# Wider projections and larger expert-weight transfers in a one-core hybrid trunk (Mamba-2, RG-LRU, cross-attention, mixture of experts)

**Trace summary.** One profiled execution on the slowest core, in us unless ns is written; L12 is line 12 of the kernel. 1 busy time (PEld: TensorE's weight loads), 2 busy tenths in 40 slices (PEclk: granted clock), 3 DMA queues, 4 the chain that ended last, 5 costly groups with the idle time before them and its releaser, 6 DMA issues.

```text
span 1358.6 us, 16804 instructions
## 1 busy us (share of the span) xinstructions
PE 1204.8 (89%) x6542; PEld 650.2 (48%) x6542; DVE 396.9 (29%) x728; ACT 243.3 (18%) x371; POOL 236.2 (17%) x126
## 2 busy tenths in 40 slices
PE   5979769998989999999988988898998889898896
PEld 5978768898973343333423233232323233232323
DVE  2838997552341221111211011021111112111102
ACT  4466243345430000000000000000000000000001
POOL 6648655485420000000000000000000000000000
PEclk9989889998989998999999999999999999999999
DMA  7434433344698999999999999999999999999996
GB/s 222 155 94 153 126 123 98 122 158 151 223 361 333 385 413 419 417 416 420 414 423 414 420 416 417 418 415 422 414 422 414 419 418 416 420 415 422 414 420 239
DMA packets 121031, 454.55 MB, mean 335 GB/s; under 512 B 8728, under 2 KB 53984, under 8 KB 88224
## 3 DMA queue, kind: packets, MB, share of 16 engines
q1 hardware_dynamic: 118592, 451.01, 83.6%
q0 software_dynamic: 656, 1.85, 0.6%
q10 hardware_dynamic: 1744, 1.14, 0.3%
HBM read 452.92 MB, written 1.05 MB: 334 GB/s over the span
## 4 chain that ended last, share of the span: by engine, by line
PE 44%; DMA 20%; SPq 18%; DVE 13%; issue 3%; ACT 2%; POOL 1%; DVEq 0%; POOLq 0%; ACTq 0%
SPq L353 17%; PE misc L1107 16%; DMA ring<-in_w_down_dram 14%; PE misc L1160 8%; DMA ring<-in_w_gate_up_dram 6%; PE wide L834 5%; DVE xbc L1326 5%; PE wide L808 4%; PE misc L1079 2%; PE wide L1086 2%; DVE kT L1362 2%; DVE scratch L1414 1%; PE misc L1095 1%; PE wide L820 1%; DVE scratch L1595 1%
## 5 line engine op out<-in xcount | busy, mean ns | idle before, releaser
L1107 PE MATMUL misc<-ring,scratch 128*64 128x512 f32 x1984 | 452.5, 600 | 30.7 <-DMA ring<-in_w_gate_up_dram 29.9
L1107 PEld LDWEIGHTS misc<-ring,scratch 128*64 128x64 f32 x1984 | 131.6, 137 | 333.6 <-issue 229.3
L1160 PE MATMUL misc<-ring,scratch 128*64 128x512 f32 x1024 | 228.3, 595 | 28.0 <-DMA ring<-in_w_down_dram 17.0
L467 POOL TENSOR_TENSOR w_lo<-ring,w_hi 128x1024 fp32r<-128x1024 f32 x88 | 223.1, 2555 | 139.5 <-ACT w_hi L557 139.2
L1578 DVE TENSOR_SCALAR scratch<-misc 128x512 f32<-128x512 f32 x32 | 22.1, 692 | 519.1 <-PE misc L1107 519.1
L1160 PEld LDWEIGHTS misc<-ring,scratch 128*64 128x64 f32 x1024 | 74.8, 137 | 171.2 <-issue 156.4
L557 ACT ACTIVATE w_hi<-ring 128x1024 fp32r<-128x1024 f32 x88 | 92.2, 1054 | 110.3 <-PE wide L808 55.5
L808 PE MATMUL wide<-aT_hi,w_hi 128*128 128x256 f32 x384 | 82.9, 299 | 18.3 <-ACT w_hi L557 17.5
L808 PE MATMUL wide<-aT_lo,w_hi 128*128 128x256 f32 x384 | 81.4, 295 | 0.0
L1079 PE MATMUL misc<-scratch,xn 128*128 128x128 f32 x544 | 67.1, 283 | 12.7 <-DVE scratch L1579 10.4
L1595 DVE COPY scratch<-misc 128x512 f32<-128x512 f32 x16 | 11.1, 692 | 223.4 <-PE misc L1160 223.4
(11 more groups left out here) (285 smaller groups left out, 1027.8 us busy)
## 6 DMA issues: line engine op xcount, KB each, us to landing
ring<-in_w_gate_up_dram SPq DMA_DIRECT2D x248, 1024.0 KB, 20.8
ring<-in_w_down_dram SPq DMA_DIRECT2D x128, 1024.0 KB, 18.8
ring<-in_w_in_dram SPq DMA_DIRECT2D x20, 1024.0 KB, 5.3
ring<-in_w_kv_dram SPq DMA_DIRECT2D x8, 1024.0 KB, 5.3
ring<-in_w_out_dram SPq DMA_DIRECT2D x8, 1024.0 KB, 5.0
ring<-in_w_q_dram SPq DMA_DIRECT2D x4, 1024.0 KB, 5.0
ring<-in_w_o_dram SPq DMA_DIRECT2D x4, 1024.0 KB, 5.0
xbc<-in_w_gate_up_dram SPq DMA_DIRECT2D x4, 1024.0 KB, 13.0
```

What stands on the lines that cost most here:

```text
L467: pool.tensor_tensor(w_lo[:, n % UNITS, :, :], slot_view(slot)[:, KH * half:KH * (half + 1), :], w_hi[:, n % UNITS, :, :], ALU.subtract).t ...
L1107: last = pe.matmul(ps[SLOTS * half:SLOTS * (half + 1), n * BANK:(n + 1) * BANK], xsel[:, k, SLOTS * b:SLOTS * (b + 1)], weights(p, chunk)[ ...
L1160: last = pe.matmul(pair_ps[0][SLOTS * b:SLOTS * (b + 1), n * BANK:(n + 1) * BANK], actT[:, b, f % 4, SLOTS * (f // 4):SLOTS * (f // 4 + 1) ...
```

**Starting point.**

| | before |
|---|---|
| median of 3 runs | 1359.59 us |
| time of the profiled execution | 1360.36 us |
| span of the profiled execution | 1358.6 us |
| TensorE busy | 1204.8 us (89%) |
| HBM bytes read | 452.92 MB (334 GB/s over the span) |
| chain that ended last | PE 44%, DMA 20%, SyncE's queue 18%, DVE 13% |
| gate/up transfers into the ring | 248 of 1024 KB, 20.8 us from issue to landing (median) |
| down transfers into the ring | 128 of 1024 KB, 18.8 us |

**Task.**

```python
h = x
h = h + hybrid_mixer(rmsnorm(h, norm_mix), w_in, ..., w_out)              # w_in 1024 x 5136, w_out 2048 x 1024
h = h + memory_cross_attention(rmsnorm(h, norm_xattn), rmsnorm(mem, norm_mem), w_q, w_kv, w_o)
h = h + moe_ffn(rmsnorm(h, norm_moe), w_router, b_router, w_gate_up, b_gate_up, w_down, b_down)
out = rmsnorm(h, norm_final)

# moe_ffn: each token goes to the top 4 of 32 experts; for the rows xb of one expert e
gu = xb @ w_gate_up[e] + b_gate_up[e]                                     # 1024 x 2048 weights
g_ = minimum(gu[..., ::2], 7.0)
u_ = clip(gu[..., 1::2], -7.0, 7.0)
act = (u_ + 1.0) * (g_ * sigmoid(1.702 * g_))
y = act @ w_down[e] + b_down[e]                                           # 1024 x 1024 weights
```

**Modification.** Three things change. The projections whose rows are tokens (the v half of `w_kv`, `w_out`, `w_o`) use matmuls of 512 columns in place of 256: a chunk is now 512 input rows by 512 columns. A down chunk gives each partition two adjacent rows of the weights, 8 KB contiguous, where it had two rows 128 apart. Gate/up weights come in transfers of 2 MB that fill two neighbouring slots, with two adjacent rows (16 KB contiguous) for each partition. The order of rows over partitions that this gives is matched by stride-2 reads of the tokens and activations, by a reordered gain and router weight. `kT` and `v` become one tensor, which with `xbc` holds the four extra slots; `h` is no longer one of them.

```diff
-        kT = sb("kT", [P, KT, S])
-        v = sb("v", [P, T, D])
+        vk = sb("vk", [P, 2, SLOT])
+        kT = vk[:, 1, :].rearrange("p (k s) -> p k s", k=KT)
+        v = vk[:, 0, :].rearrange("p (t d) -> p t d", t=T)
...
+        xT = scratch[:, 4352:6400].rearrange("p (k s) -> p k s", k=KT)
...
-        extra = [v[:, :, :].rearrange("p t d -> p (t d)"), xbc[:, 0:8, :].rearrange("p k s -> p (k s)"),
-                 xbc[:, 8:16, :].rearrange("p k s -> p (k s)"), h[:, :, :].rearrange("p t d -> p (t d)")]
+        extra_pair = [xbc[:, :, :].rearrange("p k s -> p (k s)"), vk[:, :, :].rearrange("p a s -> p (a s)")]
+        extra = [extra_pair[n // 2][:, n % 2 * SLOT:(n % 2 + 1) * SLOT] for n in range(4)]
...
+            if n >= 2 * UP_CHUNKS:
+                pe.wait_ge(down_landed[slot_of(n)], p * 16 + 16)
+            elif n % 2 == 0:
+                at = extra_of(p, n)
+                if at is not None:
+                    pe.wait_ge(extra_landed[at // 2], 16 * (p + 1))
+                else:
+                    pe.wait_ge(up_landed[slot_of(n) // 2], up_fills(p, n) * 16)
...
-        up_v = w_gate_up[0].rearrange("e (k p) n -> e k p n", p=P)
-        down_v = w_down[0].rearrange("e (c k p) n -> e c p k n", k=2, p=P)
+        HALF_COLS = D // 2
+
+        def rows_chunk(w, n):
+
+            return w[:, KH * (n % 2):KH * (n % 2 + 1), n // 2 * HALF_COLS:(n // 2 + 1) * HALF_COLS]
+        up_v = w_gate_up[0].rearrange("e (c p k) n -> e c p (k n)", k=2, p=P)
+        down_v = w_down[0].rearrange("e (c p k) n -> e c p (k n)", k=2, p=P)
...
-            rest_of_dense = ([w_kv_v[:, :, n * CHUNK_COLS:(n + 1) * CHUNK_COLS] for n in range(KV_CHUNKS)]
-                             + [w_out_v[half, :, :, n * CHUNK_COLS:(n + 1) * CHUNK_COLS]
-                                for half in (1, 0) for n in range(4)]
+            rest_of_dense = ([w_kv_v[:, :, n * CHUNK_COLS:(n + 1) * CHUNK_COLS] for n in range(4)]
+                             + [rows_chunk(w_kv_v[:, :, D:2 * D], n) for n in range(4)]
+                             + [rows_chunk(w_out_v[half], n) for half in (1, 0) for n in range(4)]
                              + [w_q_v[:, :, n * CHUNK_COLS:(n + 1) * CHUNK_COLS] for n in range(Q_CHUNKS)]
-                             + [w_o_v[:, :, n * CHUNK_COLS:(n + 1) * CHUNK_COLS] for n in range(O_CHUNKS)])
+                             + [rows_chunk(w_o_v, n) for n in range(O_CHUNKS)])
...
+            def up_pair(experts, n, dst, landed):
+
+                src = up_v[bass.ds(experts[n // UP_CHUNKS], 1), n % UP_CHUNKS // 2].rearrange("e p n -> p (e n)")
                 sp_.dma_start(dst, src).then_inc(landed, 16)
 
-            def ring_chunk(experts, n):
-                expert_chunk(experts, n, ring[:, slot_of(n), :], ring_landed[slot_of(n)])
+            def ring_up(experts, n):
+                slot = slot_of(n)
+                up_pair(experts, n, ring[:, slot:slot + 2, :].rearrange("p a n -> p (a n)"), up_landed[slot // 2])
+
+            def ring_down(experts, n):
+                e, c = experts[n % 2], (n - 2 * UP_CHUNKS) // 2
+                src = down_v[bass.ds(e, 1), c].rearrange("e p n -> p (e n)")
+                sp_.dma_start(ring[:, slot_of(n), :], src).then_inc(down_landed[slot_of(n)], 16)
...
-            for n in (10, 11, 8, 9):
-                ring_chunk((0, 1), n)
+            for n in (10, 8):
+                ring_up((0, 1), n)
             sp_.wait_ge(chunk_used, O0 + 1)
-            for n in range(3):
-                expert_chunk((0, 1), RING + n, extra[n], extra_landed[n])
-            for n in range(DENSE_RING):
-                staged(DENSE + n)
-                ring_chunk((0, 1), (DENSE + n) % DENSE_RING)
+            for n in range(2):
+                up_pair((0, 1), RING + 2 * n, extra_pair[n], extra_landed[n])
+            staged(DENSE + 2)
+            ring_up((0, 1), 0)
             sp_.wait_ge(chunk_used, DENSE)
-            for n in range(DENSE_RING, 8):
-                ring_chunk((0, 1), n)
-            sp_.wait_ge(misc_filled, MISC_AT["norm3_0"] + 1)
-            expert_chunk((0, 1), RING + 3, extra[3], extra_landed[3])
-            for n in range(len(extra)):
-                used(sp_, 0, n)
-                ring_chunk((2, 3), n)
-            for n in range(RING + len(extra), PAIR_CHUNKS):
+            for n in (2, 4, 6):
+                ring_up((0, 1), n)
+
+            for n in (0, 2):
+                used(sp_, 0, n + 1)
+                ring_up((2, 3), n)
+            for n in range(2 * UP_CHUNKS, PAIR_CHUNKS):
                 used(sp_, 0, n - RING)
-                ring_chunk((0, 1), n)
+                ring_down((0, 1), n)
...
+                for n in range(start, 2 * UP_CHUNKS, 2):
+                    used(sp_, p - 1, n + 1 + RING) if n < RING else used(sp_, p, n + 1 - RING)
+                    ring_up(experts, n)
+                for n in range(2 * UP_CHUNKS, PAIR_CHUNKS):
+                    used(sp_, p, n - RING)
+                    ring_down(experts, n)
...
+            pool.dma_start(gain_moe[:, :].rearrange("p (c k) -> p c k", k=2),
+                           norm_moe[0].rearrange("(c p k) -> p c k", k=2, p=P)).then_inc(raw_landed, 16)
...
+                elif q % 2 == 0:
+                    make_hi(2 * (KV0 + q) + 6)
...
+            def every_other(rows_of, t, k):
+
+                return rows_of[:, t, :].rearrange("s (c p k) -> s c k p", k=2, p=P)[:, k // 2, k % 2, :]
...
-            def project_rows(c, src, n, first_half, last_half, needs=None):
-
-
-                def product(k, w, acts, first, last_pass):
-                    at = n % 2 * CHUNK_COLS
-                    for t in range(T):
-                        last = pe.matmul(wide[:, 2 * t + n // 2, at:at + CHUNK_COLS], acts[:, k, t * P:(t + 1) * P], w,
-                                         start=(first_half and n % 2 == 0 and first and k == 0),
-                                         stop=(last_half and last_pass and k == KT - 1), skip_group_check=True)
-                    return last
-
-                for half in range(2):
-                    split_product(c, half, src, product, needs)
+            def project_rows(c, src, n, banks, first_half, last_half, needs=None):
+
+
                 for half in range(2):
+                    u = 2 * c + half
+                    if needs:
+                        pe.wait_ge(misc_freed["dve"], frees("dve", needs[n % 2]))
+                    hi, lo = (w[:, u % UNITS, :, :].rearrange("p k s -> p (k s)").rearrange("p (k s) -> p k s", k=2)
+                              for w in (w_hi, w_lo))
+                    pe.wait_ge(hi_made, u + 1)
+                    for kk in range(2):
+                        k = KH * (n % 2) + 2 * half + kk
+                        for acts in src:
+                            for t in range(T):
+                                pe.matmul(wide[:, banks[t], :], acts[:, k, t * P:(t + 1) * P], hi[:, kk, :],
+                                          start=(first_half and k == 0 and acts is src[0]), stop=False,
+                                          skip_group_check=True)
+                    pe.wait_ge(lo_made, u + 1)
+                    for kk in range(2):
+                        k = KH * (n % 2) + 2 * half + kk
+                        for t in range(T):
+                            last = pe.matmul(wide[:, banks[t], :], src[0][:, k, t * P:(t + 1) * P], lo[:, kk, :],
+                                             start=False, stop=(last_half and k == KT - 1), skip_group_check=True)
+                    last.then_inc(half_used if half == 0 else chunk_used, 1)
...
-                        last = pe.matmul(pair_ps[1][:, k * P:(k + 1) * P], xn[:, t, k * P:(k + 1) * P],
+                        last = pe.matmul(pair_ps[1][:, k * P:(k + 1) * P], every_other(xn, t, k),
                                          pick[:, t, :], start=(t == 0), stop=(t == T - 1))
...
+                turns = act_sb[:, b, :].rearrange("s (c p k) -> s c k p", k=2, p=P)
                 for j in range(4):
-                    last = pe.transpose(pair_ps[0][:, j * P:(j + 1) * P], act_sb[:, b, j * P:(j + 1) * P], ident[:, :])
+                    last = pe.transpose(pair_ps[0][:, j * P:(j + 1) * P], turns[:, j // 2, j % 2, :], ident[:, :])
```

More of the change, by code:

```diff
@@ L51 @@
 LCW, SCW, SCB, LCB, BA = 0, 32, 96, 112, 120
-BX, LAM, SNORM, NMIX, NX, NMEM, NMOE = 128, 136, 144, 152, 160, 168, 176
-PAR = 184
+BX, LAM, SNORM, NMIX, NX, NMEM = 128, 136, 144, 152, 160, 168
+PAR = 176
 MISC_USES = ([("params", "dve")]
@@ L151, in hybrid_trunk_kernel @@
         half_mask = sb("half_mask", [P, P])
+        gain_moe = sb("gain_moe", [P, KT])
         hot = sb("hot", [P, EXPERTS + SPILLS + 2])
@@ L163, in hybrid_trunk_kernel @@
         xr, ab = xbc[:, 0:8, :], xbc[:, 8:16, :]
-        xT = kT
         xdt = ring[:, 11, :].rearrange("p (t c) -> p t c", t=T)
@@ L206, in hybrid_trunk_kernel @@
         router_landed, gain_landed = sem("router_landed"), sem("gain_landed")
```

(99 more changed lines are left out.)

**Predicted.** The weight stream was taken to bound the expert part, over two thirds of the span. 1359.6 - 19 (stream) - 2 (projections) + 2 (slots) = 1340.6; predicted 1341 us, 8 times in 10 between 1331 and 1352, 0.88 faster.

**Outcome.** Faster: a run takes 1.2% less time than it did.

The changed kernel takes a median of 1342.97 us in four runs (1342.61 to 1344.07), against 1359.6 us; the ratio is 0.9878, with a 95% interval of 0.9866 to 0.9891. That is 16.6 us less. The profiled execution took 1343.19 us, with a span of 1341.3 us.

The account below looks back on a forecast made before the run.

Parts of the forecast that it names:

- The price of a packet: Expert weight stream: each packet costs some 9.7 ns beside its bytes, so 16 KB takes 610 ns, 430 GB/s.
- The 8 KB down rows: Expert part: the 134.2 MB of down weights rise from 410 to 423 GB/s, 327 to 317 us.
- The 16 KB gate/up rows: Expert part: the 268.4 MB of gate/up weights rise from 423 to 430 GB/s, 634.5 to 624 us.
- The 512-column projections: Row projections: 0.022 us saved per matmul pair, about 2 us over w_out and 1 over w_o; taken as 2 us.
- The coarser slots: Gate/up slots freed and landed in twos: refilling starts one chunk (1.7 us) later, last pair later; adds 2 us.
- The way to the other side: Expert part: waiting for 2 MB costs each of 16 pairs 2.5 us, 40 us, ending near 1380 us; slower 0.08.
- The stride-2 reads: Expert part: the stride-2 reads of xn and act_sb fall into TensorE's slack, adding no time.

**Why the prediction was right.**

**The main cause.** The kernel became 16.6 us faster chiefly because its expert weights, a stream that bounds two thirds of the span, now come in larger packets. From 480 to 1320 us the queues moved 350.86 MB before and 357.56 MB after, 417.7 and 425.7 GB/s. For the 402.7 MB of expert weights that is 964 us against 946 us. In the two profiled executions, whose spans differ by 17.3 us, the stream ended 17.7 us earlier (about 1324.1 us for 1341.8), and what stands behind it took 16.8 us before and 17.2 us after. The rate followed the packets' size and not the number of transfers: with all weights in 8 KB packets it was 421.7 GB/s, whether gate/up came in transfers of 1 MB or of 2 MB; with 16 KB gate/up packets it was 425.7 GB/s in 2 MB transfers and 424.8 GB/s in 1 MB transfers to the even and the odd partitions, and the two kernels took 1343.68 and 1343.13 us on one chip. (Which partitions a transfer goes to can change the rate far more, as the last section shows, but the change leaves that as it was.) In all these kernels a packet is one contiguous stretch of a weight row or of two adjacent ones, so the runs don't separate the size of a packet from the length of the stretch that is read.

**The price of a packet.** The prediction read from the swing of the rate (410 GB/s while down passes, 423 while gate/up does) that a packet costs 9.7 ns beside its bytes, and extended that to 16 KB: 610 ns, 430 GB/s. The runs bear the rule out, with the rates a little lower. A third of the bytes are down. From 417.7 and 421.7 GB/s over the mix, down in 4 KB packets ran at 1 / (3/417.7 - 2/421.7) = 410 GB/s, which over 16 engines is 159.9 ns a packet; 8 KB takes 310.8 ns. The difference, 150.9 ns, is 4 KB of bytes, and leaves 9.0 ns. That rule gives 612.6 ns for 16 KB. Measured, 16 KB ran at 1 / (1.5/425.7 - 0.5/421.7) = 428 GB/s, or 613 ns. The single packets recorded in the traces from 560 to 1300 us, whose times overlap a little, give the same picture: a mean of 163.5 ns for 4 KB, 313.8 for 8 KB and 614.7 for 16 KB (614.2 with the split into even and odd partitions), so 150 ns for the second 4 KB and 301 ns for the next 8 KB. The packets come to 410, 422 and 428 GB/s at 4, 8 and 16 KB, each step half of the one before, and without the 9.0 ns the same rule gives 434 GB/s. The Trainium skill, in "DMA: Bandwidth & Descriptors", section "Where 436 GB/s comes from", puts the ceiling of the on-chip memory's 16 ports at 435.2 GB/s. The traces agree with it as a ceiling: none of these rates is above it.

**The 8 KB down rows.** By the prediction's rates this part of the stream shrinks from 327 to 317 us. The kernel before with this change alone took 1350.96 us beside 1360.22: 9.3 us (7 to 13 by the interval), near the 10 foreseen.

**The 16 KB gate/up rows.** The prediction had 10 us for them (268.4 MB at 423 and at 430 GB/s, 634.5 against 624 us). With the gate/up packets of the changed kernel put back to 8 KB, and its 2 MB transfers kept, it took 1348.56 us, 5.6 us more than the changed kernel; the rates, 421.7 and 425.7 GB/s, give 9 us over all the weights. The 8 KB kernel and a second set of runs of the changed kernel ran on different chips: by their ratios to the kernel before on the chip of each, 0.9906 and 0.9873, the difference is 4.5 us. The profiled executions of the two differ by 7.7 us, and the 8 KB kernel's runs spread over 4 us, so the size of this term is known only as 4 to 9 us, somewhat less than the predicted 10. The rate of the 16 KB packets explains part of that, 428 GB/s for the 430 foreseen.

**The 512-column projections.** The prediction had 2 us: it put 2 on w_out and 1 on w_o, and took off 1 because GpSimd's making of the low parts might hold them back. This was right in size by luck. Its own working, 0.022 us saved per pair of 256-column matmuls, gives 4.2 us for the 384 matmuls of w_out and 2.1 us for the 192 of w_o, twice what it wrote; and a pair saved less than that. With this part alone the kernel took 1357.04 us beside 1360.22, 3.2 us less (2.4 to 5 us by the interval). In its trace w_out took 45.0 us for 46.65 and w_o 21.8 us for 23.05, 2.9 us in all. A 512-column matmul of w_o took 0.227 us (21.8 us for 96), not the 0.218 us of the expert matmuls that the prediction read, so a pair saved 0.013 us. At that rate w_out would have saved 2.5 us, and it saved 1.6. GpSimd stands in the chain of waits in w_out's first half, which fits the 0.9 us between, about what the prediction allowed for it.

**The coarser slots.** The prediction added 2 us for refilling that starts one chunk later and for a later last pair. The first is in the trace: from 412 to 416 us the stream restarts at 131 GB/s for 199, though the first gate/up matmul comes 1.2 us earlier. By my estimate from these rates it restarts 5.4 us after that matmul begins, for 3.5 us before. A gap that the prediction hadn't foreseen comes with it. The windows view, first of the kernel before, then of the changed kernel:

```profile
525.00:530.00 5.00, 5.00 (x26) 1.66 (x24) 0.00 (x0) 0.00 (x0) 0.00 (x0) 1.00 1.02 421
...
525.00:530.00 5.00, 5.00 (x26) 1.57 (x24) 0.00 (x0) 0.00 (x0) 0.00 (x0) 1.00 0.93 334
```

The queues run short for about 1 us; in a second execution of the changed kernel, on another chip, the rate was 223 GB/s there, and more than 2 us were lost. The end of the chain changed too: before, TensorE waited for the last down transfer until 1343.63 us, 15.0 us ahead of the end; now it waits last for the final 2 MB of gate/up, until 1306.34 us, and the 35.0 us from there hold no wait for weights. As the stream ends 17 us ahead of the end in both kernels, the later last pair cost next to nothing. By the times, the price of the coarser slots was smaller than 2 us: the kernel with 8 KB gate/up packets in 2 MB slots gained 11.7 us, where the 8 KB down rows and the 512 columns, each alone, gained 9.3 and 3.2, together 12.5. The 0.8 us between them is within the spread of the runs, and in the traces the later restart (1.9 us) and the gap at 525 us (1 us) add up to 3 us, so the size of this term stays between 1 and 3 us.

**The sum.** By the times the terms came to -9.3, -3.2, +0.8 and -5.6, or -17.3 us. They add up by construction, from the 1360.22 us that the kernel before took beside these runs; from its 1359.6 us beside the changed kernel the difference is 16.6 us. The prediction had 19: 19 less for the stream, where the times give 14.9 and the rates 18, 2 less for the projections, where 3.2 came, and 2 more for the slots, where 0.8 came. The mechanism was right, and part of the closeness of the sum is that its errors ran against each other.

**The way to the other side.** The prediction's strongest way to a slower kernel was that in each of 16 pairs TensorE would lose the landing of one more megabyte from the stream, 2.5 us each, and end near 1380 us. It didn't happen, because the stream doesn't stop while TensorE waits: a 2 MB transfer takes 23 us from issue to landing, and at 426 GB/s one passes in 4.9 us, so there are several in flight. From 480 us to the last pair the queues stay full, apart from the short gap at 525 us. The group rows show it. The idle time ahead of the gate/up matmuls went up, from 30.7 to 36.7 us, and that ahead of the down matmuls went down, from 28.0 to 13.6 us. The rows of the kernel before, then those of the changed kernel (busy time and mean ns, then idle time before and what ended it):

```profile
L1107 PE MATMUL misc<-ring,scratch 128*64 128x512 f32 x1984 | 452.5, 600 | 30.7 <-DMA ring<-in_w_gate_up_dram 29.9 <-DVE scratch L1569 0.8
L1160 PE MATMUL misc<-ring,scratch 128*64 128x512 f32 x1024 | 228.3, 595 | 28.0 <-DMA ring<-in_w_down_dram 17.0 <-ACT scratch L749 11.0
...
L1141 PE MATMUL misc<-ring,scratch 128*64 128x512 f32 x1984 | 445.8, 598 | 36.7 <-DMA ring<-in_w_gate_up_dram 35.9
...
L1195 PE MATMUL misc<-ring,scratch 128*64 128x512 f32 x1024 | 223.3, 593 | 13.6 <-ACT scratch L779 13.6
```

What ended the waits ahead of down was a weight transfer before (17.0 of the 28.0 us), and now is ScalarE's copy of the turned activations.

**The stride-2 reads.** The prediction put them into TensorE's slack. The gather's matmuls went from a mean of 283 to 290 ns, 70.5 us busy for 67.1 over the whole kernel, and those that turn the activations from 280 to 294 ns, 22.0 us for 20.1. The stream is what the expert part waits for, so I take these 5 us of TensorE's time to be hidden behind it; the reads were not tried alone.

**What to carry to other kernels.**

Where a kernel is bound by a weight stream with full queues, look at how the rate changes with the kind of transfer that is passing: two packet sizes in one trace give the fixed cost of a packet, and from it what a larger one is worth. Any order of the contraction's rows will do if both operands share it, so two adjacent rows can be given to a partition to double a packet, at the price of a stride-2 read of the other operand; the gain per byte halves with each doubling (here 9.3 us for 4 to 8 KB of a third of the bytes, 4 to 9 us for 8 to 16 KB of two thirds). Transfers of 2 MB gained nothing here over 1 MB with the same packets, and slots freed in twos cost 1 to 3 us, so they are worth it only for the packets. Predicted terms should be multiplied out again from their rate and count before they are added up: the 3 us for w_out and w_o were half of the 6.3 us that their own rate gave, and only a smaller saving per matmul made them fit.

**What the runs showed of the hardware.**

A transfer's choice of partitions mattered far more than its packets. With each 2 MB split into a transfer to partitions 0 to 63 and one to 64 to 127, gate/up came at 210 and 218 GB/s in two stretches of 20 us with full queues, half the rate; the kernel took 2115.59 us (1991.2 us in the fastest of its four runs). With the same bytes split into even and odd partitions it ran at 424.8 GB/s and took 1343.13 us. The Trainium skill, in "SBUF — State Buffer", section "Door 1: The DMA port swizzle", states that partitions 0 to 63 reach only 8 of the 16 ports, with 218 GB/s as their limit. The trace agrees, at 210 and 218 GB/s; and by the section's table of ports the even partitions reach all 16, which fits the full rate of that split.

In the slowed kernel TensorE was busy 15.26 and 10.62 of 20 us in two stretches, and its mean granted clock in both was 0.74, part of the time at 2.4 GHz and part at 1.2 GHz (from 690 to 790 us single gate/up matmuls took 592 to 1116 ns); from 750 to 760 us, where it was busy 9.10 of 10 us, it was 1.00. So the kernel with the long waits for weights also had slower matmuls: 768 ns a gate/up matmul on the mean, for 598 ns in the changed kernel.
